# First output-product tile of a memory attention moved between its later score tiles, and its first row loads requested earlier

## What was changed

TensorE makes the two halves of tile 0's output product inside the attention's loop, one after the transposes of tile 4 and one after those of tile 5, into `pair[3]` instead of `pair[0]`; it waits there for the weights and for the first four copies into `oF2`. VectorE adds this tile to its rows in its own loop, between the scaling of tile 6 and that of tile 7. TensorE's second product with the values waits for that add, since it writes `pair[3]` too. SyncE requests the rows of tiles 0 and 1 once all scores are done (`mem_scores`), ahead of the router's weights. The later loops begin their products and adds at tile 1.

```diff
--- before.py
+++ after.py
@@ -577,19 +577,20 @@
             slot_wait(sp, 2)
             expert_load(0, 0)
 
+            sp.wait_ge(S("mem_scores"), 2 * NT)
+            for par in range(2):
+                sp.wait_ge(S(f"rows_stored{par}"), 16 * NT // 2 + 8 * NT)
+            for t in range(2):
+                sp.dma_start(xr3[t], x2_dram[t * P:(t + 1) * P, :]).then_inc(S(f"rows_full{t}"), 16)
             sp.wait_ge(S("co_taken"), 8)
             sp.dma_start(w_r[:, :, 0:4], I["w_group_2"][0].rearrange("(k p) n -> p k n", p=P)).then_inc(S("vectors_in"), 16)
             sp.dma_start(w_r[:, :, 4:36], I["w_router_2"][0].rearrange("(k p) n -> p k n", p=P)).then_inc(S("vectors_in"), 16)
             sp.dma_start(b_r[:, 0:4], I["b_group_2"][0].partition_broadcast(P)).then_inc(S("vectors_in"), 16)
             sp.dma_start(b_r[:, 4:36], I["b_router_2"][0].partition_broadcast(P)).then_inc(S("vectors_in"), 16)
             for t in range(NT + 1):
-                if t < NT:
-                    if t >= 2:
-                        sp.wait_ge(S(f"rows_stored{t % 2}"), 16 * (t // 2) + 16 * NT)
-                        sp.wait_ge(S("rows_normed"), t - 1 + 2 * NT)
-                    else:
-                        for par in range(2):
-                            sp.wait_ge(S(f"rows_stored{par}"), 16 * NT // 2 + 8 * NT)
+                if 2 <= t < NT:
+                    sp.wait_ge(S(f"rows_stored{t % 2}"), 16 * (t // 2) + 16 * NT)
+                    sp.wait_ge(S("rows_normed"), t - 1 + 2 * NT)
                     sp.dma_start(xr3[t % 2], x2_dram[t * P:(t + 1) * P, :]).then_inc(S(f"rows_full{t % 2}"), 16)
                 if t >= 1:
                     sp.wait_ge(S("rows_ready"), t + 2 * NT)
@@ -1272,6 +1273,12 @@
                                             kF2[:, h], start=True, stop=True)
                 last.then_inc(S("mem_scores"), 1)
 
+            w_co = ring[:, 3].rearrange("p k n -> p (k n)").rearrange("p (k n) -> p k n", n=D)
+
+            def co_product(t, c, o):
+                return products(o[:, c * HALF:(c + 1) * HALF],
+                                [(oF2[:, k, t * P:(t + 1) * P], w_co[:, k, c * HALF:(c + 1) * HALF]) for k in range(MH)])
+
             xb_scores(0)
             xb_scores(1)
             for t in range(NT):
@@ -1283,8 +1290,16 @@
                 for n in range(8):
                     last = nc.tensor.transpose(pair[2][:, n * P:(n + 1) * P], ex2[t % 2][:, n * P:(n + 1) * P], ident)
                 last.then_inc(S("mem_turned"), 1)
+                if t == 4:
+                    slot_ready(pe, 3)
+                    pe.wait_ge(S("co_taken"), 4)
+                    co_product(0, 0, pair[3])
+                if t == 5:
+                    co_product(0, 1, pair[3]).then_inc(S("o_rows_ready"), 1)
                 if t % 4 == 3:
                     pe.wait_ge(S("probs_t_taken"), NT + t + 1)
+                    if t == 7:
+                        pe.wait_ge(S("rows_ready"), 2 * NT + 1)
                     for h in range(MH):
                         n = MH * (t // 4) + h
                         if n >= 2:
@@ -1293,23 +1308,18 @@
                                  [(kvM[m][:, HALF + h * P:HALF + (h + 1) * P], pT2[:, 2 * h + m]) for m in range(2)]
                                  ).then_inc(S("co_ready"), 1)
 
-            slot_ready(pe, 3)
             pe.wait_ge(S("co_taken"), 8)
-            w_co = ring[:, 3].rearrange("p k n -> p (k n)").rearrange("p (k n) -> p k n", n=D)
 
             def router(t):
                 return products(pair[3][:, t * 36:(t + 1) * 36],
                                 [(regA[:, k, t * P:(t + 1) * P], w_r[:, k]) for k in range(KT)])
 
             for t in range(NT + 1):
-                if t < NT:
+                if 1 <= t < NT:
                     if t >= 2:
                         pe.wait_ge(S("rows_ready"), t - 1 + 2 * NT)
-                    for c in range(2):
-                        last = products(pair[t % 2][:, c * HALF:(c + 1) * HALF],
-                                        [(oF2[:, k, t * P:(t + 1) * P], w_co[:, k, c * HALF:(c + 1) * HALF])
-                                         for k in range(MH)])
-                    last.then_inc(S("o_rows_ready"), 1)
+                    co_product(t, 0, pair[t % 2])
+                    co_product(t, 1, pair[t % 2]).then_inc(S("o_rows_ready"), 1)
                 if t >= 1:
                     pe.wait_ge(S("rows_normed"), t + 2 * NT)
                     if t >= 2:
@@ -2358,8 +2368,12 @@
                       ).then_inc(S("mem_probs"), 1)
                 if t + 2 < NT:
                     mem_max(t + 2, NT, P ** -0.5)
+                if t == NT - 2:
+                    v.wait_ge(S("o_rows_ready"), 2 * NT + 1)
+                    v.wait_ge(S("rows_full0"), 16 + 16 * NT)
+                    tt(xr3[0], pair[3], xr3[0], ALU.add).then_inc(S("rows_ready"), 1)
             for t in range(NT + 1):
-                if t < NT:
+                if 1 <= t < NT:
                     x = xr3[t % 2]
                     v.wait_ge(S("o_rows_ready"), 2 * NT + t + 1)
                     v.wait_ge(S(f"rows_full{t % 2}"), 16 * (t // 2 + 1) + 16 * NT)
```

## What the kernel has to compute

```
q = rms_norm((rms_norm(x, norm_cx) @ w_cq) per head, cq_norm)        # 4 heads of 128
p = softmax(q @ k.T * 128**-0.5)                                     # 1024 x 256 per head
o = concat over heads of p @ v                                       # 1024 x 512
x = x + o @ w_co                                                     # 1024 x 1024: "the output product"
h = rms_norm(x, norm_ffn)
logits = h @ w_group + b_group, h @ w_router + b_router              # 4 + 32 columns
out = x + mixture_of_experts(h, logits)                              # 2 of 32 experts per row
```

## Baseline

| what | value |
|---|---|
| time, median of 3 (lowest to highest) | 2996.91 us (2996.36 to 2997.79) |
| profiled execution: its own time / its span | 2994.76 us / 2992.8 us |
| TensorE busy / VectorE / ScalarE | 2727.6 us (91%) / 1201.1 (40%) / 630.0 (21%) |
| GB/s in the 40 slices, slices 29 to 40 | 64 85 178 175 318 394 396 397 394 394 400 296 |
| granted TensorE clock in tenths, the same slices | 9 8 8 6 9 9 9 9 9 9 9 7 |

### One profiled run, no edit

One profiled execution on the slowest core, in us unless ns is written; L12 is line 12 of the kernel. 1 busy time (PEld: TensorE's weight loads), 2 busy tenths in 40 slices (PEclk: granted clock), 3 DMA queues, 4 the chain that ended last, 5 costly groups with the idle time before them and its releaser, 6 DMA issues.

```text
span 2992.8 us, 29103 instructions
## 1 busy us (share of the span) xinstructions
PE 2727.6 (91%) x10153; PEld 1288.9 (43%) x10153; DVE 1201.1 (40%) x2315; ACT 630.0 (21%) x1315; POOL 200.4 (7%) x190
## 2 busy tenths in 40 slices
PE   7899997879999999999899988999978699999994
PEld 5333444434444445555555544444444433333331
DVE  4786614543341001355555532123143533333334
ACT  1211003003431001344343332000241011111110
POOL 3233100210000000000000000000000000000002
PEclk9999998989999999999999999999988699999997
DMA  5100100121120001000000003411125489999997
GB/s 142 64 0 28 70 15 29 64 67 32 47 100 28 21 0 46 22 22 22 22 21 29 29 1 126 176 71 63 64 85 178 175 318 394 396 397 394 394 400 296
DMA packets 153048, 362.52 MB, mean 121 GB/s; under 512 B 10917, under 2 KB 58385, under 8 KB 152945
## 3 DMA queue, kind: packets, MB, share of 16 engines
q1 hardware_dynamic: 133680, 311.35, 28.1%
q0 software_dynamic: 10016, 33.11, 3.4%
q10 hardware_dynamic: 9248, 16.79, 1.5%
HBM read 316.64 MB, written 44.56 MB: 121 GB/s over the span
## 4 chain that ended last, share of the span: by engine, by line
PE 65%; DVE 14%; issue 9%; DMA 4%; ACT 3%; DVEq 2%; POOL 1%; POOLq 1%; SPq 1%; ACTq 0%
PE psum L180 42%; PE psum L1358 7%; PE psum L1353 3%; PE psum L1393 3%; DVE ho_mx L1825 3%; ACT e L1648 2%; DMA slots<-in_w_gate_up_dram 2%; PE psum L1388 2%; DVEq L1824 2%; DVE wmix L1825 1%; PE psum L895 1%; DVE wmix L2260 1%; PE psum L1022 1%; PE psum L1375 1%; PE psum L849 1%
## 5 line engine op out<-in xcount | busy, mean ns | idle before, releaser
L180 PE MATMUL psum<-regA,ring 128*128 128x512 f32 x1536 | 679.1, 601 | 10.7 <-issue 5.9
L180 PE MATMUL psum<-ring,regA 128*128 128x384 f32 (+1 forms) x1280 | 457.1, 514 | 3.0 <-DVE regC L1825 1.4
L180 PEld LDWEIGHTS psum<-regA,ring 128*128 128x128 f32 x1536 | 293.5, 193 | 383.6 <-issue 380.7
L180 PEld LDWEIGHTS psum<-ring,regA 128*128 128x128 f32 x1280 | 242.1, 193 | 193.8 <-issue 69.0
L180 PE MATMUL psum<-regB,ring 128*128 128x512 f32 x512 | 221.5, 593 | 0.6 <-issue 0.6
L180 PEld LDWEIGHTS psum<-regB,ring 128*128 128x128 f32 x512 | 97.2, 190 | 123.6 <-issue 123.6
L1358 PE MATMUL psum<-slots,xgT 128*64 128x512 f32 x672 | 148.8, 596 | 0.0
L1648 ACT ACTIVATE e<-psum,ho_nm 128x256 f32<-128x256 f32 (+7 forms) x128 | 93.6, 736 | 118.7 <-DVE ho_nm L1825 114.6
L180 PE MATMUL psum<-ring,regC 128*128 128x512 f32 x256 | 111.3, 593 | 2.8 <-DVE regC L1825 2.8
L180 PE MATMUL psum<-ring,regB 128*128 128x512 f32 x256 | 112.6, 599 | 0.9 <-DVE regB L2144 0.9
L180 PE MATMUL psum<-vv,wmT 128*128 128x128 f32 x576 | 79.9, 286 | 14.4 <-ACT wmT L1630 12.6
(11 more groups left out here) (496 smaller groups left out, 3035.9 us busy)
## 6 DMA issues: line engine op xcount, KB each, us to landing
slots<-in_w_gate_up_dram SPq DMA_DIRECT2D x21, 4096.0 KB, 27.7
slots<-in_w_down_dram SPq DMA_DIRECT2D x21, 2048.0 KB, 18.1
w_gu<-in_w_gate_up_dram SPq DMA_DIRECT2D x10, 4096.0 KB, 29.6
ring<-in_w_in_dram SPq DMA_DIRECT2D x40, 512.0 KB, 5.6
w_dn<-in_w_down_dram SPq DMA_DIRECT2D x10, 2048.0 KB, 19.1
ring<-in_w_in_dram SPq DMA_DIRECT2D x8, 2048.0 KB
x_scratch<-xr SPq DMA_DIRECT2D x24, 512.0 KB, 2.6
y_scratch<-zeros POOLq DMA_DIRECT2D x1, 10752.0 KB, 45.8
```

Of the source, the lines that this page charges most:

```text
L180: last = nc.tensor.matmul(o, l, r, start=(n == 0), stop=(n == len(terms) - 1))
```

## A guess before measuring

The output loop's start was taken to be bound by a string of transfers, not TensorE. Terms -7.1 - 7.7 - 2.8 + 1.8 + 1.0 gave -14.8 us, predicting 2982.1 us, range 2977.0 to 2988.5.

## Measured

| what | before | after |
|---|---|---|
| median (lowest to highest), 10 runs each | 2996.64 us (2991.64 to 3003.22) | 2987.56 us (2980.56 to 2992.93) |
| profiled execution: its own time / its span | 2994.76 us / 2992.8 us | 2989.67 us / 2987.7 us |
| TensorE busy / VectorE / ScalarE | 2727.6 / 1201.1 / 630.0 us | 2731.2 / 1201.7 / 630.2 us |
| granted clock in tenths, slices 29 to 40 | 9 8 8 6 9 9 9 9 9 9 9 7 | 9 8 9 6 9 9 9 9 9 9 9 7 |

What follows compares the result with a forecast made beforehand.

Steps and rivals of the forecast that it cites:

- The start of the output loop is bound by transfers: Output loop's start: router weights requested first, one request holding SyncE 9.62 us, delay the first rows; TensorE idles 7.7 us.
- What is removed, 17.6 us: Path into the output loop: tile 0's product 7.1 us, TensorE's idle time 7.7 and the slow restart 2.8 disappear.
- The slip of the attention's tail, 1.8 us net: Attention's end: last values product starts 3.5 us later but runs nearer 7.1 than 8.80; the 1.24 add largely hides.
- The delay of tile 2's rows, allowed at 1.0 us: Output loop: SyncE's held request delays tile 0's store and so tile 2's load; 1.0 us allowed.
- Everything behind moves along: After the last router product: routing, third expert's weights and the rest of the program move by the same 14.8 us.
- The strongest way to no gain: Expert stage: a weight stream that begins no earlier swallows the gain, ending near 2997 us; chance of within 0.2%: 0.05.

## Afterwards

### Why the prediction was right about the direction and too large in size

The main cause of the gain is the early request of the first rows. With that alone the stretch from the start of tile 6's scores to the start of the last tile's transposes shrank by 11.1 us (110.64 to 99.55) and the kernel ran 10.8 us faster; the whole change gave 9.44 in the stretch and 9.6 in the time, where 14.8 were forecast. The moved product took its 7.1 us out of the loop and brought 2.9 and 5.7 back elsewhere, so that the stretch of the whole change is 1.65 us longer than that of the loads alone; in the time the two cannot be told apart.

- **The start of the output loop is bound by transfers (right).** The prediction said that the first rows set the first transposes, since they are requested behind a request of SyncE for a small bias that stood 9.62 us (the held request below). With the rows there early, the transposes followed the product ahead of them without idle time, where TensorE had idled for 7.98 us.
- **What is removed, 17.6 us: a product of 7.1, idle time of 7.7, a slow restart of 2.8 (right in sum, but the product's part hangs on the others).** From the end of the attention's last copy to the start of tile 1's transposes the time fell from 32.8 to 14.8 us, so 18.0 less. The early rows alone brought the idle time and the restart, 11.1 us. The product has its worth only behind them: with only the product moved, TensorE's idle time grew from 7.98 to 14.75 us, by nearly what the product had taken, and the stretch fell by 1.84 us. With the rows early and tile 0's store early as well, the product was worth 4.0 us (99.55 without it, where no tile waited for its rows, and 95.52 with it), about its 7.1 less the 2.9 of the next term.
- **The slip of the attention's tail, 1.8 us net (too small).** The prediction put a later start of the last product with the values at 3.5 us and took the difference from 8.80 to 7.1 off again, as TensorE would stay busy ahead of it. The product did start later, by 2.9 us, but the faster run did not come: 8.83 us against 8.79. TensorE had not stayed busy: it had idled 2.01 and 1.10 us just ahead, and the granted clock of the stretch was 0.82. The 2.01 us end with VectorE, whose add of tile 0 stands in the chain ahead of tile 7's scaling and did not hide as forecast; the 1.10 end with a copy. With the product moved alone, its halves one tile later and no add there, TensorE idled only the 1.10, the clock stayed at 1.00 and the same work took 7.13 us. Net 2.9, not 1.8.
- **The delay of tile 2's rows, allowed at 1.0 us (the step that failed).** Tile 2's rows go into the buffer of tile 0's, so they can be loaded only when those are stored, and the changed kernel requests that store behind the held request. The prediction saw this; it gave the delay a size without working it out. The transposes of tile 2 came 11.8 us after those of tile 1 instead of 9.5, and those of tile 3 another 12.95 after that instead of 9.5: 2.25 for the wait and 3.4 for the clock that fell to 0.74 after 2.08 us of idleness, 5.7 in all. Two things were left out: that the store itself takes 4.74 us there, before the load's 4.24 can begin, and that a short idle time of TensorE can bring a slow stretch behind it. With tile 0's store requested before the router's weights, both the idle time and the slow stretch vanished, the whole stretch was 5.68 us shorter (95.52) and the kernel 15.3 us faster than before: the shown cause of the shortfall.
- **The sum.** -18.0 + 2.9 + 5.7 = -9.4 us, which is what the trace shows; predicted were -17.6 + 1.8 + 1.0 = -14.8. The errors hardly cancel: 4.7 of the 5.4 us between the two sums are the delay of tile 2's rows.
- **Everything behind moves along (right, within the scatter).** The request of the third expert's weights came 110.21 us after the start of tile 6's scores, where it had come after 119.65, so 9.44 sooner. From there to the end the traces took 639.9 us before, 642.2 after and 640.5 to 641.5 in the four other kernels; the whole program lost about 9.6 us (6.3 to 12.9). The strongest way to no gain, an expert stage set by a weight stream that does not begin earlier, did not come.

Where the hold comes from was not asked by the prediction, which took it as given. It comes from the 4 MB of expert weights that ScalarE begins to request 0.6 us before SyncE requests the router's weights: with those 4 MB requested behind the square of tile 6, the request that had held SyncE for 9.69 us took 1.80, and the stretch of the changed kernel fell from 101.20 to 95.52 us, as with the early store. The Trainium skill, "DMA: Bandwidth & Descriptors", section "Issuing engines are not separate DMA queues", says that transfers started by different engines run on the same 16 DMA engines and interleave; the trace agrees: beside the 4 MB the router's weights landed 13.2 us after their request, and 3.5 us without them. Beyond that the runs show that SyncE pays for ScalarE's requests with 7.9 us of its own time. Of the clock the Trainium skill, "TensorE: Matmul & The Clock Gate", section "What's actually happening", says that the throttled state is the default and that activity releases it; the rows here agree: behind the pause of 2.08 us the granted clock was 0.74 over 13.2 us, and with TensorE at work again 0.98 over the next 34.7.

The moved product thus needs the early loads and something more. Loads alone: 99.55 us. Loads and product: 101.20, since TensorE then reaches tile 2 before its rows do. Loads, product and an earlier store: 95.52. Not tried: whether an add of tile 0 at another place would keep the clock up in the last product with the values; the 1.7 us there stay open.

### What to carry to other kernels

When work is taken off an engine that waits for something else, it becomes idle time (here 6.8 of the product's 7.1 us); look for the next wait of the same queue before counting it, and price it with the transfers in their order (here store, then load into the same buffer), not one of them. A request that stands long at its queue may be held by another engine's large transfers: move those, or put the urgent store ahead of them. A pause of 2.08 us on TensorE was followed by 13.2 us that took 3.4 us longer, so price a pause with its slow restart.

### What the runs showed that was not expected

SyncE's request of a 2 KB bias took 9.4 to 9.7 us in the five kernels that had ScalarE's 4 MB outstanding, and 1.80 us in the one without (one trace of each). The granted clock fell to 0.74 for 13.2 us after an idle time of only 2.08 us, behind 26 us at 1.00. The price of a slow restart did not follow the length of the pause: the way from tile 0's transposes to tile 1's, 7.74 us without a pause ahead of it, took 3.0 us more behind 7.98 us of idle time and 1.5 more behind 14.75.
